# A weight ring of 18 slots instead of 16, with front tensors inside the two new slots and the final norm weights loaded last

**Trace summary.** One profiled execution on the slowest core, in us unless ns is written; L12 is line 12 of the kernel. 1 busy time (PEld: TensorE's weight loads), 2 busy tenths in 40 slices (PEclk: granted clock), 3 DMA queues, 4 the chain that ended last, 5 costly groups with the idle time before them and its releaser, 6 DMA issues.

```text
span 1138.6 us, 13225 instructions
## 1 busy us (share of the span) xinstructions
PE 1036.9 (91%) x5546; PEld 469.6 (41%) x5546; DVE 301.0 (26%) x703; ACT 137.7 (12%) x205; POOL 2.9 (0%) x12
## 2 busy tenths in 40 slices
PE   6999998899999998989898989899898979898986
PEld 5886754334334343434233333333333424342332
DVE  2986523231212212112121203020302121211222
ACT  3011311011010101010101010101010100101011
POOL 1000000000000000000000000000000000000000
PEclk9999999899999999999999999999999999999999
DMA  9942354799999999999999999999999999999994
GB/s 340 350 185 81 149 205 168 321 401 420 420 422 421 420 421 421 421 421 422 420 421 421 420 422 421 421 422 420 421 422 421 420 421 421 421 421 420 422 421 171
DMA packets 67630, 426.98 MB, mean 375 GB/s; under 512 B 7812, under 2 KB 7984, under 8 KB 18384
## 3 DMA queue, kind: packets, MB, share of 16 engines
q1 hardware_dynamic: 65856, 424.03, 90.6%
q10 hardware_dynamic: 1712, 2.05, 0.6%
HBM read 425.01 MB, written 1.05 MB: 374 GB/s over the span
## 4 chain that ended last, share of the span: by engine, by line
PE 63%; DMA 33%; issue 2%; DVE 1%; SPq 1%; ACT 0%; DVEq 0%
PE ps L1256 38%; DMA ring<-in_w 32%; PE ps L1223 5%; PE ps L996 5%; PE ps L1300 3%; PE ps L982 3%; PE ps L1084 2%; PE ps L992 1%; PE ps L1282 1%; DMA ring<-in_w_in 1%; SPq L324 1%; PE ps L1039 1%; PE ps L1231 0%; PE ps L1272 0%; PE ps L1311 0%
## 5 line engine op out<-in xcount | busy, mean ns | idle before, releaser
L1256 PE MATMUL ps<-ring,xg 128*64 128x512 f32 x2112 | 482.2, 598 | 28.4 <-issue 14.0
L1256 PEld LDWEIGHTS ps<-ring,xg 128*64 128x64 f32 x2112 | 148.1, 136 | 299.6 <-issue 292.1
L1256 PE MATMUL ps<-ring,aT 128*64 128x512 f32 x960 | 218.2, 596 | 42.8 <-DMA ring<-in_w 25.6
L845 DVE TENSOR_TENSOR pre<-ps,b1T 128x256 f32<-128x256 f32 x64 | 24.2, 420 | 463.7 <-PE ps L1272 463.7
L1256 PEld LDWEIGHTS ps<-ring,aT 128*64 128x64 f32 x960 | 73.5, 136 | 164.9 <-issue 164.0
L887 DVE TENSOR_TENSOR h<-h,ps 128x512 f32<-128x512 f32 x64 | 44.1, 688 | 257.2 <-PE ps L1300 257.2
L1223 PEld LDWEIGHTS ps<-sel,n 128*128 128x128 f32 x512 | 62.6, 200 | 30.4 <-issue 23.5
L1223 PE MATMUL ps<-sel,n 128*128 128x128 f32 x512 | 68.6, 290 | 6.5 <-DVE sel L830 6.5
L506 ACT ACTIVATE xg<-ps 128x512 f32<-128x512 f32 x32 | 19.1, 597 | 436.6 <-PE ps L1223 436.6
L1300 PE MATMUL ps<-y,gsel 128*128 128x512 f32 x128 | 70.7, 640 | 0.8 <-ACT y L538 0.8
L996 PE MATMUL ps<-nT,ring 128*128 128x256 f32 x256 | 56.9, 381 | 0.0
(11 more groups left out here) (195 smaller groups left out, 430.9 us busy)
## 6 DMA issues: line engine op xcount, KB each, us to landing
ring<-in_w SPq DMA_DIRECT2D x384, 1024.0 KB, 26.9
ring<-in_w_in SPq DMA_DIRECT2D x14, 1024.0 KB, 15.0
ring<-in_w_out SPq DMA_DIRECT2D x4, 1024.0 KB, 8.4
h<-in_x SPq DMA_DIRECT2D x2, 512.0 KB, 4.2
wrow<-in_norm_w ACTq DMA_DIRECT2D x1, 512.0 KB, 10.9
wrow<-in_final_w ACTq DMA_DIRECT2D x1, 512.0 KB, 3.6
out<-h SPq DMA_DIRECT2D x1, 512.0 KB, 3.1
out<-h SPq DMA_DIRECT2D x2, 256.0 KB, 2.8
```

The costliest lines, as they stand in the source:

```text
L845: last = w.tensor_tensor(dst[:, :, at], src[:, :, at], b1T[:, part, bass.ds(es[k], 1)].to_broadcast([P, 4, BLK]), ALU.add)
L1256: last = mm(ps[at, bank, :], x[:, chunk, at], ring[:, slot, part * CW:(part + 1) * CW], start=(chunk == 0), stop=(chunk == C - 1))
```

**Old kernel.**

| | before |
|---|---|
| time, median of 3 runs | 1142.24 us (1140.14 to 1146.34) |
| the profiled execution's own time | 1140.42 us |
| its span | 1138.6 us |
| TensorE busy | 1036.9 us (91%) |
| VectorE busy | 301.0 us (26%) |
| ScalarE busy | 137.7 us (12%) |
| bytes moved, mean rate | 426.98 MB, 375 GB/s |
| load of one ring slot, median from issue to landing | 26.9 us |

**Computes.**

```python
D_MODEL, SEQ, N_EXPERTS, TOP_K, D_FF = 1024, 256, 32, 4, 1024
def reference(x, ...):
    h = x
    for l in range(DEPTH):                      # DEPTH = 1
        n = _rmsnorm(h, norm1_w[l])
        proj = n @ w_in[l]                      # 7 column blocks of 512
        qz, fz_f, fz_b, iv, gz, cv, cg = jnp.split(proj, splits, axis=-1)
        a_out = _hgrn2_mixer(qz, fz_f, fz_b, iv, gz, ...)   # two gated recurrences, 4 heads
        b_out = _conformer_conv(cv, cg, ...)    # GLU, 31-tap depthwise conv, LayerNorm, swish
        h = h + jnp.concatenate([a_out, b_out], axis=-1) @ w_out[l]
        n2 = _rmsnorm(h, norm2_w[l])
        h = h + _moe(n2, router_w[l], router_b[l], w1[l], b1[l], w2[l], b2[l])
    return _rmsnorm(h, final_norm_w)

# _moe: the top 4 of 32 experts per token, softmax gates, and per expert
    hdn = xb @ w1[e] + b1[e]                    # 1024 -> 2048
    h_glu = jnp.minimum(hdn[:, :D_FF], 7.0)
    h_lin = jnp.clip(hdn[:, D_FF:], -7.0, 7.0)
    act = h_glu * jax.nn.sigmoid(1.702 * h_glu) * (h_lin + 1.0)
    return act @ w2[e] + b2[e]                  # 1024 -> 1024
```

**Modification.** The ring has 18 slots. The two new ones take the places 13 and 14 in the order of first use, and until then they hold front tensors: slot 16 `acc` and `am`, slot 17 `u` and `ad`. A load of slot 17 waits for the merge of the diagonal blocks, a load of slot 16 for the sums of the head squares. Room for the slots comes from tensors that are dropped or shared: `pre` and `gs` go (the gate products are written over `glu` and `sig`), `cmp_` lies in `y`, the constants and the norm-2 row `nrow` go to the front's space, and `wrow`, which now holds only the final norm weights, lies in a ring slot. It is loaded by the SyncE queue behind the last expert unit, instead of by ScalarE's queue ahead of the experts. Only the blocks for surplus tokens use `X_RING`.

```diff
-SLOTS = 16
+SLOTS = 18
-FIRST = [15, 6, 7, 8, 9, 10, 11, 0, 1, 12, 13, 14, 5, 3, 2, 4]
+FIRST = [15, 6, 7, 8, 9, 10, 11, 0, 1, 12, 13, 14, 17, 16, 5, 3, 2, 4]
+FINAL = FIRST[len(UNITS) % SLOTS]
+X_RING = [s for s in FIRST if s != FINAL][:X_SLOTS]
...
-        wrow = sb("wrow", [P, D])
+        wrow = ring[:, FINAL, 0:D]
...
-        ones = sb("ones", [P, T])
-        ones_v = sb("ones_v", [P, P])
-        ones_c = sb("ones_c", [P, P])
+        ones = sb("ones", [P, P])
...
-        acc = sb("acc", [P, CH, T], stack=front)
-        u = sb("u", [P, CH, T + 2 * PAD], stack=front)
+        ones_v = sb("ones_v", [P, P], stack=front)
+        ones_c = sb("ones_c", [P, P], stack=front)
+        nrow = sb("nrow", [P, D], stack=front)
+        acc = ring[:, 16, 0:CH * T].rearrange("p (c t) -> p c t", c=CH)
+        am = ring[:, 16, CH * T:2 * CH * T].rearrange("p (h i t) -> p h i t", h=H, i=NT)
+        U_END = CH * (T + 2 * PAD)
+        u = ring[:, 17, 0:U_END].rearrange("p (c t) -> p c t", c=CH)
+        ad = ring[:, 17, U_END:U_END + H * NT * SUB].rearrange("p (a j) -> p a j", j=SUB)
...
-        am = sb("am", [P, H, NT, P], stack=front)
-        ad = sb("ad", [P, H * NT, SUB], stack=front)
...
-        junk2 = (am[:].rearrange("p h i t -> p (h i t)"), q[:].rearrange(flat))
+        junk2 = (n2[:, 0, :], n2[:, 1, :])
...
-        pre = sb("pre", [P, 4, P])
...
-        gs = sb("gs", [P, C, P])
...
-        cmp_ = sb("cmp_", [1, 2, XLIST, E])
+        cmp_ = y[0:1].rearrange("p (a j e) -> p a j e", a=2, e=E)
...
                 elif slot < 15:
                     sp.wait_ge(prod, N_GROW + 2)
+                elif slot == 17:
+                    sp.wait_ge(lev, BASE + 1)
+                elif slot == 16:
+                    sp.wait_ge(oms_ps, 1)
                 sp.dma_start(ring[:, slot], weight(2 * n + k, kind, c)).then_inc(full[slot], 16)
+            sp.wait_ge(s_mm, (len(UNITS) - SLOTS) // 2 + 1)
+            sp.dma_start(wrow, final_w.partition_broadcast(P)).then_inc(fw_in, 16)
...
-            act.dma_start(wrow[:], norm2_w.partition_broadcast(P)).then_inc(w2r_in, 16)
+            act.dma_start(nrow[:], norm2_w.partition_broadcast(P)).then_inc(w2r_in, 16)
...
-            act.wait_ge(n2_ok, NT)
-            act.dma_start(wrow[:], final_w.partition_broadcast(P)).then_inc(fw_in, 16)
...
             def sigmoid(n, hf):
                 act.wait_ge(s_glu, 2 * n + hf + 1)
                 if not (isinstance(n, int) and n == 0):
-                    act.wait_ge(s_gs, 2 * (n - 1) + hf + 1)
+                    act.wait_ge(s_act, 2 * (n - 1) + hf + 1)
...
             def clamp_glu(n, es, hf):
                 dve.wait_ge(s_tg, 2 * n + hf + 1)
-                if not (isinstance(n, int) and n == 0 and hf == 0):
-                    dve.wait_ge(s_glu, 2 * n + hf)
-                biased(pre, es, GLU, hf, s_gb)
-                dve.wait_ge(s_gb, 2 * n + hf + 1)
                 if not (isinstance(n, int) and n == 0):
                     dve.wait_ge(s_gs, 2 * (n - 1) + hf + 1)
-                w.tensor_scalar(glu[:, 4 * hf:4 * hf + 4], pre[:], LIMIT, None, ALU.min).then_inc(s_glu, 1)
+                part = glu[:, 4 * hf:4 * hf + 4]
+                biased(part, es, GLU, hf, s_gb)
+                dve.wait_ge(s_gb, 2 * n + hf + 1)
+                w.tensor_scalar(part, part, LIMIT, None, ALU.min).then_inc(s_glu, 1)
 
             def gated(n, hf):
                 dve.wait_ge(s_sig, 2 * n + hf + 1)
-                if not (isinstance(n, int) and n == 0):
-                    dve.wait_ge(s_act, 2 * (n - 1) + hf + 1)
                 part = slice(4 * hf, 4 * hf + 4)
-                w.tensor_tensor(gs[:, part], glu[:, part], sig[:, part], ALU.mult).then_inc(s_gs, 1)
+                w.tensor_tensor(sig[:, part], glu[:, part], sig[:, part], ALU.mult).then_inc(s_gs, 1)
```

More of the change, by code:

```diff
@@ L264, in done @@
             return sum(STEPS) * n + C * kind + c + 1
-        X_FULL = [max(unit_slot(i)[1] for i in range(len(UNITS)) if i % SLOTS == k) for k in range(X_SLOTS)]
+        X_FULL = [max(unit_slot(i)[1] for i in range(len(UNITS)) if unit_slot(i)[0] == s) for s in X_RING]
         def level_views(ap, hh):
@@ L336, in _ @@
                                     sp.wait_ge(s_mm, sum(STEPS) * (PAIRS + i) + max((xu - X_SLOTS) // 2 + 1, 0))
-                                    sp.dma_start(ring[:, FIRST[xu % X_SLOTS]], weight(es[k], kind, c))\
-                                      .then_inc(full[FIRST[xu % X_SLOTS]], 16)
+                                    sp.dma_start(ring[:, X_RING[xu % X_SLOTS]], weight(es[k], kind, c))\
+                                      .then_inc(full[X_RING[xu % X_SLOTS]], 16)
                     sp.nop()
@@ L360, in _ @@
             g.tensor_copy(msk[:], msk_f).then_inc(msk_ok, 1)
-            g.memset(am[:], 0.0).then_inc(fills, 1)
+            g.memset(am, 0.0).then_inc(fills, 1)
         @block.scalar
@@ L429, in _ @@
             act.wait_ge(xc_ok, 1)
-            a.activation(u[:, :, 0:T], acc[:], ACT.Square).then_inc(xc2_ok, 1)
+            a.activation(u[:, :, 0:T], acc, ACT.Square).then_inc(xc2_ok, 1)
             act.wait_ge(var_ps, 1)
@@ L453, in _ @@
             act.wait_ge(av, 1)
-            a.activation(acc[:], heads(pair(3)), ACT.Square).then_inc(o2_ok, 1)
+            a.activation(acc, heads(pair(3)), ACT.Square).then_inc(o2_ok, 1)
             act.wait_ge(oms_ps, 1)
@@ L656, in merge @@
                 if k == 0:
-                    w.tensor_copy(ad[:], small(0)).then_inc(lev, 1)
+                    w.tensor_copy(ad, small(0)).then_inc(lev, 1)
                     return
                 dve.wait_ge(lev, k)
-                w.copy_predicated(ad[:], msk[:, k:k + 1, 0:SUB].to_broadcast([P, H * NT, SUB]), small(k)).then_inc(lev, 1)
+                w.copy_predicated(ad, msk[:, k:k + 1, 0:SUB].to_broadcast([P, H * NT, SUB]), small(k)).then_inc(lev, 1)
             def merge_base():
@@ L665, in merge_base @@
                 dve.wait_ge(am_ok, 1)
-                w.copy_predicated(am[:].rearrange("p h i t -> p (h i) t"),
+                w.copy_predicated(am.rearrange("p h i t -> p (h i) t"),
                                   msk[:, BASE:BASE + 1, :].to_broadcast([P, H * NT, P]),
@@ L695, in _ @@
             dve.wait_ge(mu_ps, 1)
-            w.tensor_tensor(acc[:], acc[:], ps[:, 4:5, 0:T].to_broadcast([P, CH, T]), ALU.subtract).then_inc(xc_ok, 1)
+            w.tensor_tensor(acc, acc, ps[:, 4:5, 0:T].to_broadcast([P, CH, T]), ALU.subtract).then_inc(xc_ok, 1)
             for k in range(N_GROW):
@@ L705, in _ @@
                 if k == 3:
-                    w.tensor_tensor(acc[:], acc[:], u[:, 1:2, 0:T].to_broadcast([P, CH, T]), ALU.mult).then_inc(ln_ok, 1)
+                    w.tensor_tensor(acc, acc, u[:, 1:2, 0:T].to_broadcast([P, CH, T]), ALU.mult).then_inc(ln_ok, 1)
                 if k == 4:
@@ L713, in _ @@
                 if k == 5:
-                    w.tensor_tensor(cat[:, 4:8, :], acc[:], u[:, :, 0:T], ALU.mult).then_inc(catb_ok, 1)
+                    w.tensor_tensor(cat[:, 4:8, :], acc, u[:, :, 0:T], ALU.mult).then_inc(catb_ok, 1)
             merge_base()
@@ L742, in normed_rows @@
             def normed_rows(t):
-                w.scalar_tensor_tensor(out=n2[:, t, :], in0=h[:, t, :], scalar=ssum[:, 4 + t:5 + t], in1=wrow[:],
+                w.scalar_tensor_tensor(out=n2[:, t, :], in0=h[:, t, :], scalar=ssum[:, 4 + t:5 + t], in1=nrow[:],
                                        op0=ALU.mult, op1=ALU.mult).then_inc(n2_ok, 1)
@@ L879, in activate @@
                 part = slice(4 * hf, 4 * hf + 4)
-                w.scalar_tensor_tensor(out=acts(n)[:, part], in0=lin[:], scalar=1.0, in1=gs[:, part],
+                w.scalar_tensor_tensor(out=acts(n)[:, part], in0=lin[:], scalar=1.0, in1=sig[:, part],
                                        op0=ALU.add, op1=ALU.mult).then_inc(s_act, 1)
@@ L1363, in _ @@
                                 xus = [2 * (C * kind + c) + k for k in range(2)]
-                                multiply(n, kind, c, [(FIRST[xu % X_SLOTS],
+                                multiply(n, kind, c, [(X_RING[xu % X_SLOTS],
                                                        32 * i + X_FULL[xu % X_SLOTS] + 16 * (xu // X_SLOTS + 1))
```

**Estimate beforehand.** The prediction took DMA transfers, never idle from about 240 us on, to bound the kernel: 1142.2 - 5.0 (two units moved early), other terms about nothing, = 1137.2 us. It put the likeliest at 1136.8 us, range 1133.5 to 1140.5.

**Effect.** The edit hardly moved the run time (-0.38%).

| | before | after |
|---|---|---|
| time, median | 1141.8 us (20 runs) | 1136.99 us (20 runs, 1134.9 to 1141.11) |
| ratio to before | | 0.9962, 95% interval 0.9951 to 0.9972 |
| span of the profiled execution | 1138.6 us | 1134.1 us |
| TensorE busy | 1036.9 us | 1039.6 us |
| bytes moved | 426.98 MB | 426.98 MB |

The change makes the kernel 0.4% faster, 4.3 us by the ratio. Single executions of one and the same kernel lie 5 to 8 us apart, more than this gain, so only ratios over many executions tell it. The bytes are the same and TensorE's busy time is nearly the same; what moved is when the bytes flow. The first view is busy time by stretch of the kernel after, with the columns of the earlier trace rows: start and end, length, PE, PEld, DVE, ACT, POOL with instructions, then the granted clock, the DMA share and GB/s.

What follows compares the result with a forecast made beforehand.

Steps and rivals of the forecast that it cites:

- from 240 us on the transfers set the time: From about 240 us to the end: DMA engines never idle, share 1.01, 419 to 421 GB/s, TensorE waiting for data.
- two more units move in idle time: Before 240 us: two more slots let 2 x 1.049 MB move while DMA engines stand mostly idle, at 160:170 and 180:190.
- the quieter stretches that the prediction named: DMA engines mostly idle at 160:170 (53 GB/s) and 180:190 (52 GB/s), as every slot is full.
- The rival that the new waits in the queue's order delay the first units: Queue lines for slots 17 and 16, ahead of 5, 3, 2, 4, delay first units: about 1143 us; no separate chance.
- The size, 5.0 us: After 240 us, 2.10 MB less is left to move at 421 GB/s: 5.0 us saved.
- TensorE can use it, as it waits 37.6 us for weights, more than 5.0: TensorE waits 50 times for a ring slot's data, 37.6 us in all, so it can use the 5.0 us.
- the final norm weights cost nothing: Moved behind the last unit, 0.52 MB or 1.2 us, landed before VectorE needs them at 1132.5 us; about nothing gained.
- The most likely value, 1136.8 us,: Whole kernel: likeliest time, put under the sum of 1137.2 us because the profiled run, 1140.4, lies under the median.

**Why the prediction was right.**

**The cause.** The kernel is 4.3 us faster (ratio 0.9962, 0.9951 to 0.9972) because two weight units of 1.049 MB are loaded in DMA time that stood idle before the saturated stage. With the whole change but only 16 of the slots in use the kernel took 1141.44 us (ratio 0.9996, 0.9978 to 1.0013), so the in-place products, the late norm weights and the moved front tensors are worth nothing that can be measured; in the profile of that version the last weights land at 1123.36 us, in the profile of the whole change, which differs from it by the two slots alone, at 1118.41 us, 4.95 us earlier (one execution of each). With 18 slots whose extra lead was held back until the DMA engines were never idle it took 1141.26 us (ratio 0.9995, 0.9979 to 1.0011), so depth in the saturated stage is worth nothing that can be measured either. The two intervals would each leave up to 2.5 us for these other parts; what speaks against them is that the 16-slot version lands its last weights no earlier than the kernel before (1122.62 us), and that the time follows the number of slots. With 17 slots, one unit more than before, it took 1139.71 us (0.9977, 0.9961 to 0.9994), and with 14, two fewer, 1147.13 us (1.0045, 1.0028 to 1.0062). Over the four sizes that is 2.4 us a slot. What is left is the lead, given while the DMA engines have room.

**The step "from 240 us on the transfers set the time".** It held. In the kernel before and after, the DMA share is 1.01 and the rate 421 GB/s from 300 to 1100 us, whatever the ring: also with 14 slots. The Trainium skill, DMA: Bandwidth & Descriptors, section "Where 436 GB/s comes from", puts the ceiling of a core's transfers into SBUF at 435.2 GB/s; 421 GB/s is 97% of that, which leaves a deeper ring little to raise. The traces agree: no ring size raised it. The Trainium skill, DMA: Bandwidth & Descriptors, section "Specifications", lists about 358 GB/s as the limit of HBM per core; the measured 421 GB/s lies above it, so that limit did not bind in this program on one core.

**The step "two more units move in idle time".** It held for the amount, and the profile shows the bytes: at 140 to 160 us the rate rose from 298 to 401 GB/s, 2.06 MB, and the DMA share from 0.75 to 0.98. The idle time used was the quarter of this stretch in which the DMA engines had stood idle, not the quieter stretches that the prediction named: those had 53 GB/s at 160 to 170 us and 52 GB/s at 180 to 190 us and stayed at 61 and 0 GB/s. The rival that the new waits in the queue's order delay the first units did not show: from 190 to 210 us the rate was 356 GB/s before and 354 GB/s after.

**The size, 5.0 us.** The prediction took 2.10 MB / 0.421 MB per us = 5.0 us. The ratio gives 4.3 us (3.2 to 5.6 us by its interval), and the medians of the two kernels differ by 4.8 us. In the two profiled executions the last weights land 4.21 us earlier. They are not alike up to there: in the one of after, TensorE's first expert steps came a little later. Here is the seventh expert step of the first pair in the kernel before, and then the same in the kernel after (the chain of waits: start us, us, what):

```profile
224.93 3.58 PE ps L1256 x16
```

```profile
225.59 3.58 PE ps L1259 x16
```

That is 0.66 us, and 4.21 + 0.66 = 4.87 us would be the gain without it. This reckoning is an estimate from one execution of each; whether the 0.66 us belongs to the change is open. With the same front code and 16 slots that step began at 225.07 us.

**The step "TensorE can use it, as it waits 37.6 us for weights, more than 5.0".** It held, but that row of waits does not measure it: it fell from 37.6 to 35.0 us only, and stands at 34.8 us in the profile of the whole change with 16 slots, which gained nothing. A part of the waiting stands in the profile without a named cause ("issue"), 31.3 us before and 26.2 us after. The windows show it better: TensorE begins to run out of weights later. Stretch 400 to 500 us, before and then after (length, PE busy, PEld, DVE, ACT, POOL; clock, DMA share, GB/s):

```profile
400.00:500.00 100.00, 93.70 (x442) 37.23 (x440) 18.35 (x42) 9.95 (x14) 0.00 (x0) 1.00 1.01 421
```

```profile
400.00:500.00 100.00, 97.15 (x460) 38.02 (x458) 19.76 (x46) 10.14 (x15) 0.00 (x0) 1.00 1.01 421
```

TensorE is slightly quicker than the transfers, eats up the lead in the first half of the stage, and is idle for a part of the time from then on: 6.3 us in this stretch before, 2.85 us after. A larger lead moves that point, it does not raise the rate behind it: from 500 to 1100 us both kernels executed 2474 matmuls.

```profile
500.00:1100.00 600.00, 538.98 (x2474) 212.35 (x2472) 116.22 (x277) 57.06 (x78) 0.00 (x0) 1.00 1.01 421
```

```profile
500.00:1100.00 600.00, 542.07 (x2474) 213.55 (x2472) 116.67 (x278) 56.86 (x78) 0.00 (x0) 0.99 1.01 421
```

**The step "the final norm weights cost nothing".** It held. The load before was issued at 180.8 us, in a stretch with room. Now it comes behind the last unit: issued at 1091.1 us, landed 28.6 us later, at 1119.7 us, 1.3 us behind the last weights (0.52 MB at 421 GB/s would be 1.2 us), and VectorE takes up its row product at 1128.35 us. There were 8.6 us to spare. Nor did it hold up the last weight load ahead of it, which took 27.86 us against 27.87 us before.

**The most likely value, 1136.8 us,** was set 0.4 us under the plain sum of 1137.2 us because the profiled execution lay under the median; measured were 1136.99 us. That the two meet within 0.2 us is luck in part. The sum started from 1142.2 us, the median of 3 runs, where 20 runs give 1141.8 us, and the 5.0 us taken off it stand against 4.3 us by the ratio, inside its interval but at its upper side. A gain of more than 0.5% was given a chance of 0.44, though the sum itself came to only 0.44%; the measured 0.38% has an upper end of 0.49%.

**What to carry to other kernels.**

Where a stream is saturated to the end and the buffer is already deep enough to keep it so (here 14 slots were), a larger prefetch buffer is worth what it lets flow while the stream is still idle: its bytes divided by the saturated rate, here 2.5 us for each 1 MB slot, and nothing that could be measured for depth as such. Look in the busy times by stretch for idle DMA time ahead of the saturated stage, and for front tensors that are dead by then and can lie inside the new slots. A queue that waits long for free slots (347 us here, 350 us after) says nothing against the buffer while its engines stay at share 1.01.

**What the runs showed of the hardware.**

The same instructions ahead of the experts took different times by the granted clock. The first gather of 32 matmuls began in each case after the same router work of VectorE. Chain of waits, kernel before, then the kernel with the lead held back:

```profile
182.01 5.29 PE ps L1223 x32
```

```profile
181.61 3.84 PE ps L1228 x32
```

And the busy time of a stretch inside it, in the same order:

```profile
183.50:186.50 3.00, 3.00 (x22) 3.00 (x22) 0.41 (x2) 0.60 (x1) 0.00 (x0) 0.74 0.06 23
```

```profile
183.50:186.50 3.00, 3.00 (x24) 2.24 (x24) 0.00 (x0) 1.20 (x2) 0.00 (x0) 1.00 0.00 0
```

In the first the granted clock averages 0.74, a part of it at the lower of the two levels (1.2 GHz), in the second it stays at 1.00 (2.4 GHz), and the gather is 1.45 us shorter. In the 4 us ahead of the gather TensorE had been busy for 2.38 us in the first and 2.39 us in the second. In the kernel after the gather took 5.47 us, with 14 slots 5.42 us. What was won there stayed to the end: in the second profile the seventh expert step began 1.36 us earlier (223.57 against 224.93 us) and the last weights landed 1.19 us earlier (1121.43 against 1122.62 us), while the ratio over many executions shows no gain (0.9995). So a single profile of this kernel can be off by 1.5 us, a third of this gain, before the experts begin; why the clock fell in one and not in the other stays open.
